# Filler products of three mixers regrouped into fewer, longer runs

## What was changed

The numbers of chunks ahead of the steps of RWKV, HGRN and GLA are regrouped. The number in each unit stays the same: in RWKV, J8t's go to X4, Y16's to TW16, Y32's to TW32, Y64's to TW64, c1's to c2 and c3's to U; at the levels, l1's go to l2, l3's to l4, and l5's and l7's to l6. 24 runs go in the four units of RWKV and 32 in the eight units of HGRN and GLA.

```diff
@@ phases: rwkv_mixer
-                            dict(norm=3, tr1=8, tr2=1, J2=1, J4=1, J8t=1, X4=1, X8=2, TW16=1, Y16=1, TW32=2, Y32=1, TW64=2,
-                                 Y64=1, TA=2, TAt=1, PP=1, c0=2, c1=1, c2=1, c3=1, U=1, y=1, bg=1),
+                            dict(norm=3, tr1=8, tr2=1, J2=1, J4=1, X4=2, X8=2, TW16=2, TW32=3, TW64=3,
+                                 TA=2, TAt=1, PP=1, c0=2, c2=2, U=2, y=1, bg=1),
@@ phases: linear_mixer, hgrn
-                              lambda n: dict(var=1, l0=12 if n == 0 else 5, l1=1, l2=1, l3=1, l4=1, l5=1, l6=1, l7=1, kt=3,
+                              lambda n: dict(var=1, l0=12 if n == 0 else 5, l2=2, l4=2, l6=3, kt=3,
                                              psi=2, y=3 if n == 0 else 2) | (dict(l0=3, kt=4, psi=3) if n == 2 else {}),
@@ phases: linear_mixer, gla
-                              lambda n: dict(var=1, l0=9 if n == 0 else 5, l1=1, l2=1, l3=1, l4=1,
-                                             l5=1, l6=1, l7=1, kt=2 if n == 0 else 3, psi=2, y=3)
+                              lambda n: dict(var=1, l0=9 if n == 0 else 5, l2=2, l4=2, l6=3,
+                                             kt=2 if n == 0 else 3, psi=2, y=3)
                               | (dict(l0=3, kt=4, psi=3) if n == 1 else {}),
```

## What the kernel has to compute

```python
def chunk_gated_linear_attention(q, k, v, log_g):      # GLA and HGRN2 branches
    def step(S, inp):
        qc, kc, vc, gc = inp
        b = jnp.cumsum(gc, axis=2)
        diff = b[:, :, :, None, :] - b[:, :, None, :, :]
        decay = jnp.where(causal, jnp.exp(jnp.where(causal, diff, 0.0)), 0.0)
        scores = jnp.einsum('bhtd,bhsd,bhtsd->bhts', qc, kc, decay)
        o = jnp.einsum('bhts,bhse->bhte', scores, vc) + jnp.einsum('bhtd,bhde->bhte', qc * jnp.exp(b), S)
        ...

def rwkv7_recurrence(r, w, k, v, kk, a):               # RWKV7 branch
    def step(state, inp):
        rt, wt, kt, vt, kkt, at = inp
        sa = jnp.einsum('bhvk,bhk->bhv', state, kkt)
        state = state * wt[:, :, None, :] - sa[..., None] * (kkt * at)[:, :, None, :] + vt[..., None] * kt[:, :, None, :]
        return state, jnp.einsum('bhvk,bhk->bhv', state, rt)

z = x @ w_in[i]                                        # 1024 x 1024 by 1024 x 7696
```

## Baseline

| what | value |
|---|---|
| median of 3 runs | 3285.53 us |
| the profiled execution, its time and its span | 3288.68 us, 3286.5 us |
| TensorE busy (PE) | 3244.4 us, 99% |
| VectorE, ScalarE, GpSimd busy | 57%, 41%, 41% |
| filler matmuls L291, x_hi with w_hi | 832, mean 427 ns |
| filler matmuls L291, x_hi with w_lo | 832, mean 393 ns |
| filler matmuls L291, x_lo with w_hi | 832, mean 392 ns |
| granted TensorE clock, mean | 0.997 |

### Its profile

The page is one execution under the profiler, slowest core; times in us unless marked ns, Lnnn a source line. Parts: engine busy times, 40 slices in busy tenths (PEclk is TensorE's granted clock), DMA queues, the critical chain, the costliest instruction groups (busy, mean ns, idle before and its releaser), DMA issues.

```text
span 3286.5 us, 48647 instructions
## 1 busy us (share of the span) xinstructions
PE 3244.4 (99%) x19042; PEld 2622.2 (80%) x19042; DVE 1872.9 (57%) x2504; ACT 1347.6 (41%) x2153; POOL 1352.3 (41%) x850
## 2 busy tenths in 40 slices
PE   9999999999999999999999999999999999999998
PEld 7877787777778878888788878888886888888886
DVE  6333425646446779777783446434663266555678
ACT  5333324343224464333443355224423353445444
POOL 4312124545322846544525654541112665454102
PEclk9999999999999999999999999999999999999999
DMA  4221213232537323333563344332343332345664
GB/s 129 75 65 59 69 56 114 79 100 72 147 93 247 114 80 101 97 106 100 200 200 100 94 120 123 103 117 87 114 133 108 121 96 80 120 157 196 217 194 148
DMA packets 413346, 388.83 MB, mean 118 GB/s; under 512 B 23584, under 2 KB 329632, under 8 KB 410304
## 3 DMA queue, kind: packets, MB, share of 16 engines
q1 hardware_dynamic: 386208, 341.68, 33.8%
q10 hardware_dynamic: 26912, 44.05, 3.9%
HBM read 295.58 MB, written 90.08 MB: 117 GB/s over the span
## 4 chain that ended last, share of the span: by engine, by line
PE 45%; DVE 3%; ACT 1%; issue 1%; POOL 0%; DMA 0%; DVEq 0%; ACTq 0%
PE psum L2152 18%; PE psum L5169 9%; PE psum L2792 8%; PE psum L3404 5%; PE psum L1737 2%; PE psum L1780 1%; PE psum L2828 1%; DVE ffn_form_lo L5158 0%; PE psum L1767 0%; DVE conv L3167 0%; DVE acc L5205 0%; ACT w_hi L2084 0%; PE psum L1755 0%; PE psum L1757 0%; DVE w_lo L2686 0%
## 5 line engine op out<-in xcount | busy, mean ns | idle before, releaser
L2103 POOL TENSOR_TENSOR w_lo<-w_raw,w_hi 128x1024 fp32r<-128x1024 f32 (+1 forms) x226 | 548.1, 2425 | 964.0 <-ACT w_hi L2084 962.0
L2084 ACT ACTIVATE w_hi<-w_raw 128x1024 fp32r<-128x1024 f32 (+1 forms) x227 | 234.6, 1034 | 396.2 <-PE psum L2152 338.9
L291 PE MATMUL psum<-x_hi,w_hi 128*128 128x512 f32 x832 | 355.0, 427 | 3.1 <-ACT gate L335 3.0
L291 PE MATMUL psum<-x_hi,w_lo 128*128 128x512 f32 x832 | 326.9, 393 | 0.0
L291 PE MATMUL psum<-x_lo,w_hi 128*128 128x512 f32 x832 | 326.4, 392 | 0.0
L2152 PE MATMUL psum<-x_hi,w_hi 128*128 128x512 f32 x816 | 312.6, 396 | 3.7 <-DVE w_lo L2112 1.9
L2152 PE MATMUL psum<-x_lo,w_hi 128*128 128x512 f32 x816 | 308.0, 390 | 0.0
L2152 PE MATMUL psum<-x_hi,w_lo 128*128 128x512 f32 x816 | 307.9, 390 | 0.0
L2686 POOL TENSOR_TENSOR w_lo<-w_raw,w_hi 128x512 fp32r<-128x512 f32 x117 | 159.0, 1360 | 127.5 <-ACT w_hi L2659 117.3
L291 PEld LDWEIGHTS psum<-x_hi,w_hi 128*128 128x128 f32 x832 | 156.8, 188 | 48.8 <-issue 14.9
L2152 PEld LDWEIGHTS psum<-x_hi,w_hi 128*128 128x128 f32 x816 | 153.2, 188 | 39.9 <-issue 5.1
(11 more groups left out here) (849 smaller groups left out, 7997.2 us busy)
## 6 DMA issues: line engine op xcount, KB each, us to landing
w_raw<-in_w_in SPq DMA_DIRECT2D x99, 512.0 KB, 4.5
merge_raw<-gates ACTq DMA_DIRECT2D x48, 512.0 KB, 4.7
x_raw<-mlp_forms SPq DMA_DIRECT2D x76, 256.0 KB, 3.4
gates<-gate SPq DMA_DIRECT2D x32, 512.0 KB, 3.0
w_raw<-in_w_mlp_out SPq DMA_DIRECT2D x54, 256.0 KB, 3.3
mlp_forms<-mlp_staged SPq DMA_DIRECT2D x13, 1024.0 KB, 3.9
w_raw<-in_w_ffn_up SPq DMA_DIRECT2D x24, 512.0 KB, 3.9
ffn_x_raw<-ffn_forms SPq DMA_DIRECT2D x46, 256.0 KB, 3.7
```

The lines of the kernel that those rows point to most:

```text
L291: last = pe.matmul(bank, w[:, k, :], x[:, k, half(h)], start=(k == 0 and j == 0), stop=(k == KT - 1 and j == 2))
L2084: act.activation(self.view(self.c.wh, i), self.view(self.c.wr, i), ACT.Copy).then_inc(self.sig["w_hi"], 1)
L2103: pool.tensor_tensor(self.view(self.c.wl, i), self.view(self.c.wr, i), self.view(self.c.wh, i).bitcast(F32), ALU.subtract).then_inc(self.s ...
```

## Measured

The edit cost 0.80% of the run time.

The kernel after the change takes 3312.99 us (median of 4 runs, 3311.91 to 3314.11), the kernel before beside it 3285.90 us (median of 4 runs): 27 us slower, ratio 1.0080, 95% interval 1.0067 to 1.0092, which is 22 to 30 us. The forecast was 3310 us, range 3297 to 3324. The profiled executions have spans of 3310.5 and 3286.5 us, 24.0 us apart; the one of the kernel before took 3288.68 us, 2.8 us above its median, which is most of the 3 us between 27 and 24.

A forecast was written before the change was run, and what follows sets the result against it. The prediction took TensorE, busy 99% of the span, to bound the kernel. Waits laid bare at the levels (+12 us) and in RWKV's solve and carry (+24), less saved switches (11), gave +25 us, 3310 us, range 3297 to 3324.

The forecast's parts named there:

- TensorE sets the time: All four mixers: TensorE is busy 99% of the span, so the change is worth saved switches against waits left uncovered.
- Saved switches: Entering and leaving a run on TensorE: some 0.2 us for each of 56 moved runs, 11 us given back.
- Levels: HGRN and GLA: the level behind each joined pair waits for its operands, 1.5 us in each of 8 units, +12 us.
- Solve and carry of RWKV: RWKV: bare gaps of 6.5 us in each of 4 units, 26 us, less some 2 us already idle, +24 us.
- Y32 and Y64: RWKV solve: second products of doublings, waiting bare for ScalarE's 1.01 us copy of the first, 1.5 us each.
- J8t and Y16: RWKV solve: about 1 us bare each, Y16 behind RB and J8t behind X2 and RK.
- The carry: RWKV: c1 and c3 left with bare gaps of 0.75 us each, in each of 4 units.
- The strongest way to the other side: Side engines ahead, solve evacuations sooner: under 5 us exposed, switches give back 11, 3279 us; faster by over 0.2%: 9%.

## Looking back

### Why the prediction was right

The main cause is that the moved runs (filler products or transposes of the large product) had been covering waits of TensorE for ScalarE, VectorE and GpSimd. The kernel became 27.1 us slower (3285.9 to 3313.0 us; 24.0 us between the profiled spans), and with the runs ahead of only four steps of RWKV (the second doublings Y32 and Y64, the carry's c1 and c3: 16 of the 56 runs) put back where they were, it took 3293.9 us, 19.1 us less.

- **TensorE sets the time, so a bare wait counts in full.** It was said that filler products only move and that every uncovered wait and every saved switch shows in the end. Right: TensorE's idle time grew with the span at the same 19042 matmuls, and the differences of steps in RWKV (19.6 us) and at the levels (4.7 us) add to 24.3 us, beside 24.0 us of the spans.
- **Saved switches, 11 us (0.2 us a run).** A switch is TensorE's way from short matmuls into a run and back out. Right in size beside the steps of 64 by 64: two runs that took 1.58 us each take 2.94 us joined, 0.22 less, and where the join laid no wait bare the whole gain was 0.34 us. Over-sized beside the carry's steps of 128 by 128: the joined run is 0.11 us shorter (2.83 against 2 x 1.47 us), but the step behind a bare wait issued in 0.22 us in place of 0.14, and over whole steps next to nothing was left. The 48 joins beside steps of 64 by 64 at 0.22 us are again about 11 us.
- **Levels (the eight score steps of HGRN and GLA), +12 us of waits, +5.6 net of switches.** Right: the waits for GpSimd rose from 5.5 to 17.3 us, the eight units took 4.7 us more, and with the new level tables alone the kernel took 4.2 us more.
- **Solve and carry of RWKV, +24 us of waits, +19 net of switches.** The sum was right and its parts were not. With RWKV's table alone the kernel took 17.0 us more, in the profiled execution after the change 19.6. Y32 and Y64 were forecast at 1.3 us net each and measured 1.1 (8.8 us in the trace, and 9.1 us slower with these two joins alone). J8t and Y16 were over-sized: 1 us bare each was forecast, 6.4 us net in all, and they cost 2.1 us at full clock, nearly all from J8t, as the 16 short matmuls of RK or RB cover most of the wait. The carry was under-sized: 4.4 us net was forecast (eight waits of 0.75 us less eight switches of 0.2 us), 5.6 us came in the trace, and 5.2 us with the carry's joins alone. Its waits were 0.71 us each; the term that was wrong is the switch, which gave back nothing there.
- **The clock was left out.** The prediction had no term for it. Two stretches at half clock stood in RWKV in the profiled execution after the change and none before, 1.6 us each. One followed a bare wait of 2.05 us ahead of J8t in the second unit, the other a bare wait of 2.01 us ahead of Y64 in the third. Their 3.2 us made up for most of what J8t and Y16 lacked. That a bare wait brings them is likely and not shown. The eight traces have six bare waits of 2.0 us or more in RWKV (the kernel before has none); a stretch at half clock followed four of them, and none stands in RWKV without one. The other two, ahead of J8t with RWKV's table alone and ahead of Y64 with the joins of Y32 and Y64 alone, were followed by full clock.
- **The strongest way to the other side, side engines a level ahead and early evacuations, 3279 us,** did not come: TensorE waited 0.8 to 1.6 us for GpSimd at two levels of every unit. But the switches that it counted on are real. Where runs were joined without laying a wait bare (l7's to l6, U's to c3, X4's to J8t, 16 runs), the kernel took 3278.3 us, 8.6 us less than before. That is more than the switches are worth (12 of 0.34 us beside steps of 64 by 64, about 4 us, and nothing at U), because two runs ahead of l6 also cover what it had waited for.

What stays open: RWKV's table alone (+17.0) and the level tables alone (+4.2) add to 21 us, the two together measured 27. In the same way the joins of Y32 and Y64 alone (+9.1) and of the carry alone (+5.2) add to 14.3 us, and putting all of them back gave 19.1. The intervals (12 to 21 and 2 to 8 us for the two tables, 22 to 30 us for the whole) allow it. In the profiled executions the gap is smaller. Counted from RWKV's first filler product to the end of the span, the two tables alone took 16.8 and 4.1 us more than the kernel before and the whole change 23.9, which leaves 3.0 us; of these 1.8 us are stretches at half clock in RWKV (3.2 us after the whole change, 1.4 with RWKV's table alone). Ahead of that product, where the change does nothing, the traces differ by 2 us: it starts at 121.0 to 121.1 us in three of them (before, after, the carry's joins alone) and at 118.7 to 119.1 us in the other five. No run settles the rest.

### What to carry to other kernels

Filler on a busy TensorE is worth what it covers, not how evenly it lies: before a run is moved, read from the timeline how far the next step's operands are behind it (an evacuation of 1 us on ScalarE left 1.6 us bare), and set against that the switch saved, which was 0.2 to 0.3 us here beside steps of 64 by 64 and next to nothing beside steps of 128 by 128. Join runs ahead of the step whose operands come latest, and take them from the step that waits for nothing. A list of waits counts only from the modelled end of a matmul; differences of starts between the same steps of two traces gave the loss to a few tenths.

### What the runs showed of the hardware

- TensorE fell to half its clock after an idle time of 2.05 us: ahead of it and in the step behind it the granted clock was 1.00, from 254 to 256 us it was 0.50, and the 512-wide products started 0.43 us apart. The stretch cost 1.6 us beside the 2.05 us of the wait. It did not follow each such wait: of six waits of 2.0 us or more in RWKV, in eight traces, four were followed by a stretch at half clock, and with RWKV's table alone TensorE ran on at 0.23 us a product behind the same wait ahead of J8t.
- A stretch at half clock ahead of a step that would have waited anyway cost little: in GLA's second unit eight products started 0.43 us apart, which is 1.6 us in all, and the unit took 0.2 us more than in another kernel with the same level tables and no such stretch (23.48 for 23.31 us).
- What it costs to go from a short matmul into 512-wide products and back depends on the short one. Two runs joined are 0.22 us shorter beside steps of 64 by 64 and 0.11 us beside steps of 128 by 128. With the issue of the steps counted in, a join that laid no wait bare gave 0.34 us beside steps of 64 by 64 (l5 to l7, 4.43 to 4.09 us) and 0.01 us or less beside steps of 128 by 128 (c0 to U, 6.43 to 6.42 or 6.43 us).
